# Suffix sums of log gates: from fp32 products of precomputed sums to fp32r high and low parts in one running bank

## What was changed

The log gates are rounded to fp32r by ScalarE (`la_hi`, in two parts: blocks 4 to 6, then blocks 0 to 3) and VectorE keeps what the rounding lost (`la_lo`). All seven suffixes accumulate in one bank, from the last block to the first: a suffix adds the triangle times its own block, and the complement of the triangle times the block behind it, which completes that block's column sums. VectorE's running sums over later blocks fall away; the total is a reduction. The suffixes move: one stands between the two halves of the last value block, the others between half units of `mk0`, `mk1` and `mk2`; the last one and the total stand in the middle of `mk2`, and the split of `mk2` stands behind them. The total and the largest have the other bank.

```diff
@@ -110,9 +110,10 @@
 
     o += half(1, 0) + half(1, 1) + [("prefix_rstd",)] + half(1, 2) + half(1, 3) + [("gates_turned", 0), ("gates_turned", 1)] + half(1, 4)
     o += [("decay_z", 0), ("decay_z", 1)] + half(1, 5) + [("decay_z", 2), ("decay_z", 3)] + half(1, 6) + [("decay_z", 4), ("decay_z", 5)]
-    o += half(1, 7) + [("decay_z", 6), ("decay_logs",)] + [x for n in range(8, 13) for x in half(1, n)] + [("suffix", 6), ("suffix", 5)]
-    o += half(1, 13) + [("suffix", 4)] + split("mk0") + [("suffix", 3)] + own("mk0") + split("mk1") + [("suffix", 2), ("suffix", 1)]
-    o += own("mk1") + split("mk2") + [("suffix", 0), ("total",)] + own("mk2") + [("largest",)] + split("mk3") + own("mk3")
+    o += half(1, 7) + [("decay_z", 6), ("decay_logs",)] + [x for n in range(8, 13) for x in half(1, n)] + [("suffix", 6)] + half(1, 13)
+    o += [("suffix", 5)] + split("mk0") + [("mm", "mk0", 0), ("suffix", 4), ("mm", "mk0", 1), ("evac", "mk0"), ("suffix", 3)] + split("mk1")
+    o += [("mm", "mk1", 0), ("suffix", 2), ("mm", "mk1", 1), ("evac", "mk1"), ("suffix", 1)]
+    o += [("mm", "mk2", 0), ("suffix", 0), ("total",)] + split("mk2") + [("mm", "mk2", 1), ("evac", "mk2")] + [("largest",)] + split("mk3") + own("mk3")
     o += [("largest_spread",)]
 
     o += half(2, 0) + [("window_zeros",)] + half(2, 1) + half(2, 2) + [("decay_w", 0), ("decay_w", 1)] + half(2, 3) + half(2, 4)
@@ -233,7 +234,9 @@
 def build(nc, a, o):
     order = schedule()
     over = order.index(("prefix_end",))
-    misc = Ring([(x, MISC_OWNER[x[0]], MISC_BANKS + (PRE_BANKS if n > over else ())) for n, x in enumerate(order) if x[0] in MISC_OWNER])
+    own_bank = {"suffix": MISC_BANKS[0:1], "total": MISC_BANKS[1:2], "largest": MISC_BANKS[1:2]}
+    misc = Ring([(x, MISC_OWNER[x[0]], own_bank.get(x[0], MISC_BANKS + (PRE_BANKS if n > over else ())))
+                 for n, x in enumerate(order) if x[0] in MISC_OWNER])
     pres = [x[1:3] for x in order if x[0] == "pre" and x[3] == 1]
     pre_at = {x: i for i, x in enumerate(pres)}
     with ExitStack() as top:
@@ -262,6 +265,7 @@
         gvT, mvT, mkT = sb("gvT", [H, T]), sb("mvT", [H, T]), sb("mkT", [H, T])
         ss, rs, rs2, wsr, dif, small = sb("ss", [NP]), sb("rs", [NP]), sb("rs2", [NP]), sb("wsr", [NP, H]), sb("dif", [NP, H]), sb("small", [32])
         std = sb("std", [NP])
+        later_in, later_out = sb("later_in", [P], F32R), sb("later_out", [P], F32R)
 
         kv = Memory(nc, "a", 0, [("v", [NP, H, VX], F32), ("ks", [NP, H, DH], F32), ("kg", [NP, GK], F32)])
         kg_low = Memory(nc, "l", kv.start["kg"], [("kg", [NP, GK], F32R)])["kg"]
@@ -275,7 +279,7 @@
 
         pf = Memory(nc, "p", kv.end, [("hT_hi", [NP, KD, P], F32R), ("hT_lo", [NP, KD, P], F32R),
                                       ("w_hi", [KD, WIDE], F32R), ("w_lo", [KD, WIDE], F32R), ("pad", [560], F32),
-                                      ("la", [NP, LA], F32), ("nz", [NP, GK], F32), ("gt", [NP, P], F32),
+                                      ("la", [NP, LA], F32), ("nz", [NP, LA], F32), ("gt", [NP, P], F32),
                                       ("gtT", [NP, P], F32)])
 
         mx = Memory(nc, "m", kv.end, [("qx", [NL + 2, 2, 2, T], F32),
@@ -290,6 +294,10 @@
                                       ("C_po", [H, VX], F32), ("C_so", [H, VX], F32)])
         hd = Memory(nc, "h", max(kx.end, st.end), [("sig_r", [H, T], F32), ("sig_o", [H, T], F32), ("w1", [H, T], F32), ("w2", [H, T2], F32),
                                       ("sw1", [H, T], F32), ("sw2", [H, T2], F32), ("qs", [H, T], F32)])
+
+        la_hi = Memory(nc, "g", pf.start["nz"], [("hi", [NP, LA], F32R)])["hi"]
+        la_lo = Memory(nc, "n", pf.start["la"], [("lo", [NP, LA], F32R)])["lo"]
+        PARTS = (slice(4, NP), slice(0, 4))
 
         early = Memory(nc, "e", pf.start["la"], [("ex", [N_EXP, 2, T], F32), ("row", [8, T], F32), ("rowb", [3, T], F32),
                                                  ("la_w", [2, T], F32), ("nz_w", [2, T], F32), ("mm", [2], F32)])
@@ -470,11 +478,11 @@
             def end(mm):
                 mm.then_inc(sem("misc_filled"), 1)
 
-            def mm(x):
+            def mm(x, part=None):
 
                 j = JOB[x]
                 out = ps[:, OWN_BANKS[j % 4], 0:T]
-                if j >= 4:
+                if j >= 4 and part != 1:
                     pe.wait_ge(sem("own_taken"), j - 3)
                 if x.startswith("mo"):
 
@@ -498,7 +506,8 @@
                 wait_loaded(pe, ("w", j))
                 mov = ho["mix"] if x.startswith("out") else hw
 
-                for n in range(H if x in FIRST_OUT else 0, KD):
+                tiles = range(H if x in FIRST_OUT else 0, KD) if part is None else range(part * HALF, (part + 1) * HALF)
+                for n in tiles:
                     k = (n + H) % KD if x.startswith("out") else n
                     if j < len(PROJ):
                         pe.wait_ge(sem("hw_ready"), k // HALF + 1)
@@ -507,7 +516,8 @@
                     if x == "ffg0":
                         pe.wait_ge(sem("h2_ready"), k + 1)
                     u = pe.matmul(out, ring[:, slot_of(("w", j)), k * P:(k + 1) * P], mov[:, k, :], start=n == 0, stop=n == KD - 1)
-                u.then_inc(sem("own_done"), 1)
+                if part != 0:
+                    u.then_inc(sem("own_done"), 1)
 
             def mm_first(x):
 
@@ -569,12 +579,12 @@
             def suffix(i):
 
                 b = begin(("suffix", i))
-                pe.wait_ge(sem("later_sums"), NP - 1)
-                mm = pe.matmul(b[:, 0:LA], tri[:, :], pf["la"][:, i, :], start=True, stop=i == NP - 1)
+                pe.wait_ge(sem("la_lo"), 1 if i >= PARTS[0].start else 2)
                 if i < NP - 1:
-                    later = pf["nz"].rearrange("p a b -> p (a b)")[:, i * LA:(i + 1) * LA]
-                    mm = pe.matmul(b[:, 0:LA], ones[:, :], later, start=False, stop=True)
-                end(mm)
+                    for la in (la_hi, la_lo):
+                        pe.matmul(b[:, 0:LA], later_out[:, :], la[:, i + 1, :], start=False, stop=False, skip_group_check=True)
+                pe.matmul(b[:, 0:LA], later_in[:, :], la_hi[:, i, :], start=i == NP - 1, stop=False, skip_group_check=True)
+                end(pe.matmul(b[:, 0:LA], later_in[:, :], la_lo[:, i, :], start=False, stop=True, skip_group_check=True))
 
             def total():
                 b = begin(("total",))
@@ -857,11 +867,14 @@
             def decay_logs():
 
                 act.wait_ge(sem("z_taken"), 2 * NP)
-                S(act.activation(pf["nz"][:, :, :], pf["nz"][:, :, :], ACT.Exp))
+                S(act.activation(pf["nz"][:, :, 0:GK], pf["nz"][:, :, 0:GK], ACT.Exp))
                 act.wait_ge(sem("forget_ready"), 1)
                 S(act.activation(dif[:, :, :], dif[:, :, :], ACT.Exp))
-                S(act.activation(pf["nz"][:, :, :], pf["nz"][:, :, :], ACT.Ln, bias=ones[:, 0:1]))
+                S(act.activation(pf["nz"][:, :, 0:GK], pf["nz"][:, :, 0:GK], ACT.Ln, bias=ones[:, 0:1]))
                 S(act.activation(dif[:, :, :], dif[:, :, :], ACT.Ln, bias=ones[:, 0:1]), "logs_ready")
+                act.wait_ge(sem("la_ready"), 1)
+                for i in PARTS:
+                    S(act.activation(la_hi[:, i, :], pf["la"][:, i, :], ACT.Copy), "la_hi")
 
             def suffix(i):
                 n = NP - 1 - i
@@ -1132,22 +1145,23 @@
                 wait_filled(dve, x)
                 z = bank(x)[:, 0:GK]
                 V(dve.tensor_scalar(pf["la"][:, i, 0:GK], z, 0.0, None, ALU.min), "z_taken")
-                V(dve.scalar_tensor_tensor(out=pf["nz"][:, i, :], in0=pf["la"][:, i, 0:GK], scalar=2.0, in1=z, op0=ALU.mult,
+                V(dve.scalar_tensor_tensor(out=pf["nz"][:, i, 0:GK], in0=pf["la"][:, i, 0:GK], scalar=2.0, in1=z, op0=ALU.mult,
                                            op1=ALU.subtract), "z_taken")
                 V.tick("misc_taken_dve")
 
             def decay_logs():
                 dve.wait_ge(sem("logs_ready"), 1)
                 la = pf["la"]
-                V(dve.tensor_tensor(la[:, :, 0:GK], la[:, :, 0:GK], pf["nz"][:, :, :], ALU.subtract))
+                V(dve.tensor_tensor(la[:, :, 0:GK], la[:, :, 0:GK], pf["nz"][:, :, 0:GK], ALU.subtract))
                 V(dve.tensor_tensor(wsr[:, :, :], wsr[:, :, :], dif[:, :, :], ALU.subtract))
-                V(dve.tensor_tensor(la[:, :, GK:LA], wsr[:, :, :], valid_p[:, 0, :].unsqueeze(2).to_broadcast([P, NP, H]), ALU.mult))
-
-                later = pf["nz"].rearrange("p a b -> p (a b)")[:, 0:(NP - 1) * LA].rearrange("p (a b) -> p a b", b=LA)
-                V(dve.tensor_copy(later[:, NP - 2, :], la[:, NP - 1, :]), "later_sums")
-                for i in reversed(range(NP - 2)):
-                    V(dve.tensor_tensor(later[:, i, :], later[:, i + 1, :], la[:, i + 1, :], ALU.add), "later_sums")
-                V(dve.tensor_tensor(small[:, 0:H], later[:, 0, GK:LA], la[:, 0, GK:LA], ALU.add), "total_ready")
```

(8 more changed lines are left out.)

## The program it belongs to

```python
log_a = jax.nn.log_sigmoid((glr @ w_gla_a + b_gla_a).astype(f32)) / GLA_TAU
...
b = jnp.cumsum(ac, axis=1)
...
b_last = b[:, -1]
k_dec = kc * jnp.exp(b_last[:, None] - b)
S_new = jnp.exp(b_last)[..., None] * S + jnp.einsum('bshk,bshv->bhkv', k_dec, vc)
```

## Where the time went without the edit

| what | before |
|---|---|
| time, median of 3 runs | 399.29 us (399.19 to 399.67) |
| the profiled execution's own time | 400.13 us |
| span of its slowest core in the trace | 398.3 us |
| TensorE products busy | 380.8 us, 96% of the span |
| VectorE, ScalarE, GpSimd busy | 200.4, 124.9, 43.1 us |
| share of TensorE in the chain that ended last | 90% |
| granted TensorE clock, mean of a core | 0.993 to 0.995 |
| one own key unit, mk0: from its first product to the suffix behind it | 97.18 to 99.18 us |

### Its profile

The page is one execution under the profiler, slowest core; times in us unless marked ns, Lnnn a source line. Parts: engine busy times, 40 slices in busy tenths (PEclk is TensorE's granted clock), DMA queues, the critical chain, the costliest instruction groups (busy, mean ns, idle before and its releaser), DMA issues.

```text
span 398.3 us, 7036 instructions; the slowest of 8 cores (396.7 to 398.3 us)
## 1 busy us (share of the span) xinstructions
PE 380.8 (96%) x2744; PEld 360.3 (90%) x2744; DVE 200.4 (50%) x457; ACT 124.9 (31%) x240; POOL 43.1 (11%) x53
## 2 busy tenths in 40 slices
PE   2989999999999999999999999999999999999992
PEld 2979988888888889989999989999999999999991
DVE  2698522433815609776678568455454545400002
ACT  3544761275415394293111331120000000211111
POOL 1003200000020009444000000500000000000000
PEclk9999999999999999999999999999999999999998
DMA  7995688000520007534435152999988988749821
GB/s 213 319 319 191 154 260 282 0 2 0 150 62 2 0 1 188 193 108 157 146 121 168 45 153 87 307 274 296 302 272 256 274 256 270 259 155 279 279 70 61
DMA packets 20071, 69.05 MB, mean 173 GB/s; under 512 B 2690, under 2 KB 3238, under 8 KB 20038
## 3 DMA queue, kind: packets, MB, share of 16 engines
q1 hardware_dynamic: 19062, 67.14, 54.5%
q0 software_dynamic: 688, 1.22, 1.4%
q10 hardware_dynamic: 288, 0.24, 0.2%
HBM read 67.16 MB, written 1.43 MB: 172 GB/s over the span
## 4 chain that ended last, share of the span: by engine, by line
PE 90%; DMA 4%; DVE 3%; SPq 1%; ACT 0%; issue 0%; ACTq 0%; DVEq 0%
PE banks L509 38%; PE banks L494 11%; PE banks L536 8%; PE banks L538 7%; PE banks L537 7%; DMA ring<-in_xp 4%; PE banks L614 2%; PE banks L615 2%; PE banks L616 2%; PE banks L601 2%; PE banks L694 1%; PE banks L520 1%; PE banks L628 1%; DVE p_hT_lo L1084 1%; DVE ring L1075 1%; PE banks L573 1%
## 5 line engine op out<-in xcount | busy, mean ns | idle before, releaser
L509 PE MATMUL banks<-hw,ring 128*128 128x146 f32 x1168 | 151.8, 291 | 7.5 <-DMA ring<-in_w 7.5
L509 PEld LDWEIGHTS banks<-hw,ring 128*128 128x128 f32 x1168 | 149.1, 192 | 7.8 <-DMA ring<-in_w 7.5
L536 PE MATMUL banks<-p_w_hi,p_hT_hi 128*128 128x512 f32 (+1 forms) x168 | 61.7, 368 | 0.8 <-DVE p_hT_lo L1084 0.8
L538 PE MATMUL banks<-p_w_hi,p_hT_lo 128*128 128x512 f32 (+1 forms) x168 | 60.0, 357 | 0.0
L537 PE MATMUL banks<-p_w_lo,p_hT_hi 128*128 128x512 f32 (+1 forms) x168 | 59.9, 357 | 0.0
L494 PE MATMUL banks<-f_hid,ring 128*128 128x146 f32 x352 | 44.2, 287 | 0.0
L494 PEld LDWEIGHTS banks<-f_hid,ring 128*128 128x128 f32 x352 | 44.0, 189 | 0.0
L536 PEld LDWEIGHTS banks<-p_w_hi,p_hT_hi 128*128 128x128 f32 x168 | 31.5, 188 | 5.4 <-issue 1.0
L538 PEld LDWEIGHTS banks<-p_w_hi,p_hT_lo 128*128 128x128 f32 x168 | 31.6, 188 | 4.6
L537 PEld LDWEIGHTS banks<-p_w_lo,p_hT_hi 128*128 128x128 f32 x168 | 31.6, 188 | 4.3
L1036 ACT ACTIVATE f_ge<-f_c 128x146 f32<-128x146 f32 x22 | 7.2, 325 | 71.8 <-DVE f_c L1444 71.8
(11 more groups left out here) (333 smaller groups left out, 473.8 us busy)
## 6 DMA issues: line engine op xcount, KB each, us to landing
ring<-in_w SPq DMA_DIRECT2D x103, 512.0 KB, 5.7
ring<-in_xn SPq DMA_DIRECT2D x14, 512.0 KB, 4.9
ring<-in_xp SPq DMA_DIRECT2D x7, 512.0 KB, 10.0
m_masks<-in_masks SPq DMA_DIRECT2D x1, 657.0 KB
xw<-in_xw SPq DMA_DIRECT2D x2, 292.0 KB, 3.5
out_y<-f_y SPq DMA_DIRECT2D x1, 292.0 KB, 2.6
m_C_s<-in_sc SPq DMA_DIRECT2D x1, 258.0 KB
out_C_po<-s_C_po POOLq DMA_DIRECT2D x1, 258.0 KB, 9.7
```

Source lines behind the costliest of these rows:

```text
L509: u = pe.matmul(out, ring[:, slot_of(("w", j)), k * P:(k + 1) * P], mov[:, k, :], start=n == 0, stop=n == KD - 1)
L536: pe.matmul(out, x_hi, w_hi, start=k == 0, stop=False)
L538: u = pe.matmul(out, x_lo, w_hi, start=False, stop=k == KD - 1)
```

## Measured

Run time went up by 0.89%.

The kernel before takes 399.48 us (399.19 to 400.16, 4 runs), the changed one 403.34 us (403.24 to 403.49, 4 runs): the ratio is 1.0089, with a 95% interval of 1.0076 to 1.0101. The change makes the kernel 3.9 us slower. The forecast was 401.1 us, between 400.2 and 402.0. The ratios here leave out executions in a second, slower state of the chip (467.1 us of the kernel before, 460.5 us of one changed kernel).

The account below looks back on a forecast made before the run. TensorE was taken to bound the kernel from second to third prefix pass. Last suffix about 104.1 plus 6.6 us opens the third pass near 110.7, 1.8 us late with nothing recovered: 401.1 us, between 400.2 and 402.0.

Parts of the forecast that it names:

- TensorE bounds this stretch: From the second prefix pass to the third, TensorE issues without a gap that matters; a microsecond there is one of the end.
- ScalarE's order delays TensorE's next block by 2.2 us: ScalarE rounds 1,820 log-gate columns, 2.1 us, before emptying the prefix bank; TensorE gets it near 90.8, not 88.62.
- That costs 2.2 us: Price put on TensorE's next block getting its prefix bank near 90.8 instead of 88.62 us: 2.2 us.
- the third unit's split joins VectorE's chain ahead of the third pass: Between last suffix and third pass: the 1.23 us split lies inside VectorE's chain, 0.6 comes back; 6.0 us become 6.6.
- The saving: Suffix products on TensorE: thirteen fp32 of 0.44 us become 26 fp32r of about 0.115; 5.7 us become 3.0, 2.7 saved.
- 2.3 less 0.2 of waiting: Before the last suffix: 2.3 us of the products' saving, less some 0.2 us waiting for ScalarE on the single bank.
- The terms for the last suffix: Start moves from 102.92 to about 104.1: 2.2 us late bank, 2.3 saved, 1.0 half own unit, 0.2 waiting.

## Looking back

### Why the prediction was right in direction and too small

The main cause of the 3.9 us is the place of the rounding in ScalarE's order. ScalarE waits for the log gates and rounds them ahead of emptying a prefix bank that TensorE wants (the late bank below), so TensorE stands idle for 2.0 us. Behind that idle time the granted clock of four of the eight cores falls to the lower of its two levels, which makes their next half block 4.45 us long where a core that keeps its clock needs 2.90; the kernel's time is that of its slowest core. About 2 us that the cheaper products save do not show in the end, as TensorE idles for VectorE as long, 1.08 and 0.86 us. With the emptying put first and all else of the change kept, the kernel took 0.9996 times the time before (0.9983 to 1.0008). With a delay of the same length alone put into the kernel before, it took 1.0082 times (1.0064 to 1.0100). Undoing it takes the loss away, doing it alone makes one that agrees with it.

Point by point:

- That TensorE bounds this stretch, so that a microsecond there is a microsecond of the end, was right for time added: from TensorE's first product on the late bank to the opening of the third pass the slowest core needs 3.99 us more, the kernel 3.86. For time saved it did not hold, as the pass also waits for VectorE.
- That ScalarE's order delays TensorE's next block by 2.2 us was right: it began 2.18 us late (90.09 against 87.91), 2.02 us of it marked as idle time.
- The step that failed is the sentence "That costs 2.2 us". It priced an idle TensorE at its own length and put nothing for the clock behind it. On the slowest core the next twelve products took 4.45 us instead of 2.72. Core 1, whose clock stayed, opened the third pass 20.62 us after its wait ended (90.57 to 111.19), core 7, whose clock fell, after 22.13 (90.09 to 112.22): 1.5 us of the 2.2 by which the forecast of 401.1 us was short.
- That the third unit's split joins VectorE's chain ahead of the third pass was right: the pass opened 6.8 us after the last suffix began (105.44 to 112.22), where 6.6 was forecast. With ScalarE's order put right its waits remain, 1.09 and 0.86 us. They eat what the products save there, and the time is that of before.
- The saving was sized too high, at 2.7 us. Two fp32r products of 260 columns stand 0.12 us apart, as forecast, but the first of a group behind an own half unit takes 0.22 (99.06 to 99.28). A group of four takes 0.59 (99.06 to 99.65) where 0.46 was forecast, and all 26 take some 3.6 us, so about 2.1 us are saved. From the late bank to the last suffix the slowest core needs 15.35 us; without the 1.73 of the slow half block and the 1.0 of the half unit that moved there this is 12.6, against 14.30 before. So 1.7 us are saved there, where 2.3 less 0.2 of waiting was forecast: another 0.4 us of the shortfall. (The terms for the last suffix add up to 104.0 and not 104.1, which changes little.)

Splitting the third unit earlier and moving VectorE's last steps behind the first half block of the third pass did not help. The pass opened 2.2 us sooner, but the moved steps and their waits, 0.31 and 0.96 us, followed, and two half blocks later the time was the same (27.74 us after the late bank against 27.65). With ScalarE's order put right as well, cores that kept their clock stood where the kernel before does (26.00 us against 25.91), five cores lost another 1.6 us to the clock, and the kernel took 1.0018 times the time before (1.0007 to 1.0029).

### What to carry to other kernels

When a step with a wait is put into an engine's program order, look at what stands behind it in that order: here a 0.6 us emptying of a bank, more than 4 us late, cost 3.9 us, and the cheaper products saved about 2. Price an idle TensorE at more than its length where the stretch behind it is bound by TensorE, and on eight cores by the unluckiest of them. A saving on one engine counts only up to the next wait for another, and a wait that is moved has to be looked for at its new place.

### What the runs showed of the hardware

The fall of the clock is not settled by the idle time alone: after the same 2.0 us, four cores fell and four did not in one execution, and with the delay alone put into the kernel before three of eight did, after 2.04 to 2.06 us. With ScalarE's order put right, waits of 1.09 and 0.86 us, 3.7 us apart, were followed by no fall on any core; waits of 0.85, 0.31 and 0.97 us within 5 us were, on five. Nor do these settle it: with VectorE's steps moved and ScalarE's order left as changed, the same three waits were followed by no fall in the traced execution. What sets which core falls stays open. The Trainium skill, page "TensorE: Matmul & The Clock Gate", Part 1, names two states of the clock gate, 1.2 and 2.4 GHz; the trace agrees, with 512-column products 0.43 or 0.23 us apart on cores that run the same program.
